# Expert weights in a ring of 19 places, and routing by eight-maxima instructions, in a hybrid layer with a mixture of experts

## The diff under test

The six slots become a ring of 19 places of one chunk each. One list gives the order of all 96 chunks (gate, gate, up, up of pass m, then down, down of pass m - 1); chunk n goes to place n mod 19, and is loaded when chunk n - 19 has been used. The memory for the 19th place comes from two small broadcast tables, which move into it. Gate and up are separate matmuls of 256 columns in every pass, each with its own completion semaphore. Routing uses VectorE's `max` and `max_index`, which give the eight largest values of a row and their indices, instead of chains of reductions and comparisons.

```diff
-SLOTS = 6
-TURNS = SLOTS // 2
+WEIGHTS = []
+for _m in range(PASSES + 1):
+    if _m < PASSES:
+        WEIGHTS += [("gate", 2 * _m), ("gate", 2 * _m + 1), ("up", 2 * _m), ("up", 2 * _m + 1)]
+    if _m >= 1:
+        WEIGHTS += [("down", 2 * _m - 2), ("down", 2 * _m - 1)]
...
+        ring = (places(expert0, 0, 3) + places(early, 0, 3) + places(early, 5 * CHUNK_FLOATS, 1)
+                + places(stream, 8448, 1) + places(mid, CHUNK_FLOATS, 2) + places(gates, 0, 3) + places(stream, 0, 2)
+                + places(early, 3 * CHUNK_FLOATS, 2) + places(mid, 3 * CHUNK_FLOATS, 1) + places(mid, 0, 1))
+        def load_chunk(eng, n):
+            kind, e = WEIGHTS[n]
+            load_into(eng, ring[n % RING], kind, e, place_in[n % RING])
+        def wait_chunk(eng, kind, e):
+            n = WEIGHTS.index((kind, e))
+            eng.wait_ge(place_in[n % RING], 16 * (n // RING + 1))
...
         def pass_up(...):
-            for k in range(KD):
-                for i in range(2):
-                    ins = pe.matmul(up[WIN * i:WIN * i + WIN, :].rearrange("p (m f) -> p m f", m=2),
-                                    xw[i][:, k, :], w_gate_up[slots[i]][:, :, k, :], start=(k == 0), stop=(k == KD - 1))
-            ins.then_inc(S["up_done"], 1)
+            for part, places_in, kind, done in ((0, gate_in, "gate", "gate_done"), (1, up_in, "up", "up_done")):
+                if loaded:
+                    wait_chunk(pe, kind, loaded[0])
+                    wait_chunk(pe, kind, loaded[1])
                 for k in range(KD):
                     for i in range(2):
                         ins = pe.matmul(up[WIN * i:WIN * i + WIN, D_EXPERT * part:D_EXPERT * (part + 1)],
+                                        xw[i][:, k, :], turned_in(places_in[i])[:, k, :], start=(k == 0), stop=(k == KD - 1))
+                ins.then_inc(S[done], 1)
...
@@ SyncE queue: what is loaded ahead @@
                     if n == 3:
-                        load_expert(sp, 0, 0)
+                        for j in range(3):
+                            load_chunk(sp, j)
                     if n == n_in + 2:
...
-                        load_expert(sp, 1, 1)
-                load_down(sp, 2, 2)
+                        sp.wait_ge(hx_ready, NU)
+                        for j in range(3, 6):
+                            load_chunk(sp, j)
+                for j in range(6, 8):
+                    load_chunk(sp, j)
                 sp.wait_ge(zg_ready, 12)
-                load_expert(sp, 3, 3)
-                load_gate_up(sp, 4, 4)
-                load_down(sp, 5, 5)
-                load_one(sp, 5, 5, 1)
+                for j in range(8, 15):
+                    load_chunk(sp, j)
                 sp.wait_ge(x1_ready, 4)
-                load_gate_up(sp, 2, 2)
+                for j in range(15, 17):
+                    load_chunk(sp, j)
                 sp.wait_ge(lg_done, 2)
-                load_down(sp, 4, 4)
+                load_chunk(sp, 17)
                 sp.wait_ge(ga_done, TT * KD // 2)
-                load_one(sp, 5, 5, 0)
+                load_chunk(sp, 18)
+                for n in range(RING, len(WEIGHTS)):
+                    kind, e = WEIGHTS[n - RING]
+                    m = e // 2
+                    if kind == "gate":
+                        sp.wait_ge(FAST["gate_done"], m + 1)
+                    elif kind == "up":
+                        sp.wait_ge(FAST["up_done"], m + 1)
+                    else:
+                        sp.wait_ge(FAST["down_done"], 2 * m + 2)
+                    load_chunk(sp, n)
...
@@ route(t) on VectorE @@
-                    link(dve.tensor_reduce(R["gm"], R["lg"][:, 0:GROUPS], AX_X, ALU.max))
+                    link(dve.max(R["gm"], R["lg"][:, EXPERTS:]))
...
-                    link(dve.scalar_tensor_tensor(out=R["g4"], in0=R["lg"][:, 0:GROUPS], scalar=R["gm"], in1=c("prig"),
-                                                  op0=ALU.is_equal, op1=ALU.mult))
-                    link(dve.tensor_reduce(R["gi"], R["g4"], AX_X, ALU.max))
+                    link(dve.max_index(R["gi"], R["gm"], R["lg"][:, EXPERTS:]))
...
-                    for j, hot in enumerate((R["o1"], R["o2"])):
-                        m, idx = R["m"][:, j:j + 1], R["i"][:, j:j + 1]
-                        link(dve.tensor_reduce(m, R["el"], AX_X, ALU.max))
-                        link(dve.scalar_tensor_tensor(out=hot, in0=R["el"], scalar=m, in1=c("pri"), op0=ALU.is_equal, op1=ALU.mult))
-                        link(dve.tensor_reduce(idx, hot, AX_X, ALU.max))
-                        link(dve.tensor_scalar(hot, c("pri"), idx, None, ALU.is_equal))
-                        if j == 0:
-                            link(dve.scalar_tensor_tensor(out=R["el"], in0=hot, scalar=3 * NEG, in1=R["el"], op0=ALU.mult, op1=ALU.add))
+                    link(dve.max(R["m"], R["el"]))
+                    link(dve.max_index(R["i"], R["m"], R["el"]))
```

More of the change, by code:

```diff
@@ L24 @@
 I32 = mybir.dt.int32
+U32 = mybir.dt.uint32
 ALU = mybir.AluOpType
@@ L54 @@
 COLS = PAIRS + TWIN
-SLOTS = 6
-TURNS = SLOTS // 2
 PASSES = EXPERTS // 2
+CHUNK_FLOATS = KD * D_EXPERT
 STEP, STEP_GENERAL = 2 * P, 2 * TWIN
@@ L68 @@
 for _name, _width in (("ident", 128), ("ones", 128), ("tri", 128), ("strict", 128), ("blocks", 128), ("eps", 1), ("slot", 1), ("slot_general", 1),
-                      ("mask_chunk", 256), ("mask_tri", 256), ("iota", PAIRS), ("pri", EXPERTS),
-                      ("prig", GROUPS), ("t5hot", 384)):
+                      ("mask_chunk", 256), ("mask_tri", 256), ("iota", PAIRS), ("t5hot", 384)):
     CONST[_name] = (_at, _at + _width)
@@ L98, in constants @@
     put("iota", np.arange(PAIRS)[None, :])
-    put("pri", EXPERTS - np.arange(EXPERTS)[None, :])
-    put("prig", GROUPS - np.arange(GROUPS)[None, :])
     put("eps", EPS)
@@ L160, in build_hybrid_layer @@
         expert0 = sb("expert0", [P, EXPERT_FLOATS])
-        stream = sb("stream", [P, 2 * 4096 + TT * WIDTH])
+        stream = sb("stream", [P, 2 * 4096 + 256 + CHUNK_FLOATS])
         small = sb("small", [64, P])
         par = sb("par", [P, 64])
-        bc_norm = sb("bc_norm", [P, WIDTH + C_DV])
         bc_small = sb("bc_small", [P, 8 + 4 + EXPERTS])
@@ L173, in build_hybrid_layer @@
         first_key = sb("first_key", [P, 1])
+        places_of = sb("places_of", [P, TT * 16], U32)
         st = sb("st", [P, 256])
@@ L222, in build_hybrid_layer, with places, turned_in, rows_in @@
         result = gates[:, 0:TT * D].rearrange("p (t d) -> p t d", t=TT)
[L224 to L229, removed]
+        def places(mem, at, n):
+            return [mem[:, at + CHUNK_FLOATS * j:at + CHUNK_FLOATS * (j + 1)] for j in range(n)]
+        ring = (places(expert0, 0, 3) + places(early, 0, 3) + places(early, 5 * CHUNK_FLOATS, 1)
+                + places(stream, 8448, 1) + places(mid, CHUNK_FLOATS, 2) + places(gates, 0, 3) + places(stream, 0, 2)
+                + places(early, 3 * CHUNK_FLOATS, 2) + places(mid, 3 * CHUNK_FLOATS, 1) + places(mid, 0, 1))
+        RING = len(ring)
+        def turned_in(place):
+            return place.rearrange("p (k f) -> p k f", k=KD)
+        def rows_in(place):
+            return place.rearrange("p (f d) -> p f d", d=D)
         def stat(at, n):
@@ L250, in build_hybrid_layer @@
         mm = [stat(106 + 32 * n, 2) for n in range(3)]
-        gc08 = bc_norm[:, WIDTH:WIDTH + C_DV]
-        ga = bc_norm[:, 0:WIDTH]
+        ga = stream[:, 9216:9216 + WIDTH]
+        gc08 = stream[:, 9216 + WIDTH:9216 + WIDTH + C_DV]
         NORM1, CONVW, CONVB, QKG = 0, 8, 40, 48
@@ L311, in build_hybrid_layer @@
         v_step, a_step = sem("v_step"), sem("a_step")
[L312 to L315, removed]
+        place_in = [sem(f"place_in{n}") for n in range(RING)]
         FAST, GENERAL = ({name: sem(f"{path}_{name}") for name in
-                          ("out_done", "out_ready", "xw_ready", "up_done", "sig_ready", "step", "hid_ready",
+                          ("out_done", "out_ready", "xw_ready", "gate_done", "up_done", "sig_ready", "step", "hid_ready",
                            "key_done", "hits_done", "sel_done", "hturn_done", "hturn_read",
@@ L406, in rt_of @@
             at, found = 384 * t, {}
-            for name, n in (("lg", GROUPS + EXPERTS), ("gm", 1), ("ngm", 1), ("g4", GROUPS), ("gi", 1), ("el", EXPERTS),
-                            ("m", 2), ("i", 2), ("o1", EXPERTS), ("o2", EXPERTS), ("both", 2 * EXPERTS),
+            for name, n in (("lg", EXPERTS + 8), ("gm", 8), ("ngm", 1), ("g4", GROUPS), ("el", EXPERTS),
+                            ("m", 8), ("o1", EXPERTS), ("o2", EXPERTS), ("both", 2 * EXPERTS),
                             ("d", 1), ("ge", GROUPS), ("gs", 1), ("e2", 1), ("w", 2), ("pos", 2), ("rank", 2),
@@ L412, in rt_of, with load_into, chunk_of @@
                 at += n
+            found["gi"], found["i"] = places_of[:, 16 * t:16 * t + 8], places_of[:, 16 * t + 8:16 * t + 16]
```

(95 more changed lines are left out.)

3 lines of the change are left out of this document (removed).

## The program it belongs to

```python
def hier_moe(h, w_group, b_group, w_router, b_router, w_gate, w_up, w_down):
    glog = t @ w_group + b_group                  # 4 groups
    g_idx = argmax(glog);  p_g = softmax(glog)[g_idx]
    elog = (t @ w_router + b_router).reshape(N, 4, 8)
    ep = softmax(elog[rows, g_idx])               # 8 experts of the chosen group
    top_p, top_i = top_k(ep, 2);  top_p /= sum(top_p)
    combine = sum_k one_hot(g_idx * 8 + top_i) * (p_g * top_p)
    for e in range(32):                           # gate, up 1024 x 256, down 256 x 1024
        he = silu(t @ w_gate[e]) * (t @ w_up[e])
        out = out + combine[:, e:e + 1] * (he @ w_down[e])
```

## The kernel as it stood

| what | value |
|---|---|
| time, median of 3 runs | 594.0 us (593.47 to 594.22) |
| the profiled execution's own time | 593.94 us |
| its span in the profile | 592.0 us |
| TensorE matmuls busy | 570.7 us, 96% |
| VectorE, ScalarE, GpSimd busy | 24%, 21%, 6% |
| moved from and to memory | 150.67 MB, mean 254 GB/s |
| transfers from 400 to 560 us | 420 GB/s, engines busy 1.01 |
| shares of the chain that ended last | TensorE 85%, SyncE's queue 6%, DMA 5% |
| mean granted clock of TensorE | 0.996 |

### Profiler output for the unedited kernel

The page is one execution under the profiler, slowest core; times in us unless marked ns, Lnnn a source line. Parts: engine busy times, 40 slices in busy tenths (PEclk is TensorE's granted clock), DMA queues, the critical chain, the costliest instruction groups (busy, mean ns, idle before and its releaser), DMA issues.

```text
span 592.0 us, 7453 instructions
## 1 busy us (share of the span) xinstructions
PE 570.7 (96%) x2874; PEld 350.8 (59%) x2874; DVE 140.7 (24%) x521; ACT 122.0 (21%) x311; POOL 38.1 (6%) x39
## 2 busy tenths in 40 slices
PE   4999999999999999999999999899999999998995
PEld 4875488678757888888888457533333333333441
DVE  2440202235441121100111136312122111211312
ACT  4101213336552221500100115011111111111111
POOL 0011700100100000000033000000000000000000
PEclk9999999999999999999999999899999999999999
DMA  8849444342144412443399915699999999999982
GB/s 279 282 144 374 142 142 143 142 143 89 54 143 142 143 60 83 143 142 143 143 370 348 420 72 209 252 373 421 418 420 420 420 420 418 423 419 421 418 368 76
DMA packets 41458, 150.67 MB, mean 254 GB/s; under 512 B 6300, under 2 KB 8780, under 8 KB 29004
## 3 DMA queue, kind: packets, MB, share of 16 engines
q1 hardware_dynamic: 40640, 149.26, 64.8%
q10 hardware_dynamic: 780, 0.89, 0.5%
HBM read 149.09 MB, written 1.05 MB: 254 GB/s over the span
## 4 chain that ended last, share of the span: by engine, by line
PE 85%; SPq 6%; DMA 5%; DVE 1%; ACT 0%; issue 0%; DVEq 0%; ACTq 0%
PE piece L1506 28%; PE piece L1487 9%; PE piece L1529 7%; PE sum_ps L466 6%; PE score L466 6%; PE piece L1564 5%; DMA early<-in_w_e_up_dram 4%; SPq L418 4%; PE score L533 3%; PE piece L551 3%; PE outT_ps L533 3%; SPq L427 2%; PE score L477 1%; PE turn_ps L1414 1%; PE score L1400 1%; PE sum_ps L1456 1%
## 5 line engine op out<-in xcount | busy, mean ns | idle before, releaser
L1506 PE MATMUL piece<-mid,stream 128*128 128x256 f32 x768 | 171.6, 382 | 0.3 <-DVE st L982 0.3
L1506 PEld LDWEIGHTS piece<-mid,stream 128*128 128x128 f32 x768 | 145.6, 192 | 22.1 <-issue 3.1
L1487 PE MATMUL piece<-stream,mid 128*128 128x512 f32 x128 | 57.1, 595 | 0.0
L1529 PE MATMUL piece<-mid,stream 128*128 128x256 f32 x192 | 41.6, 379 | 0.0
L1529 PEld LDWEIGHTS piece<-mid,stream 128*128 128x128 f32 x192 | 36.6, 190 | 4.9
L1487 PEld LDWEIGHTS piece<-stream,mid 128*128 128x128 f32 x128 | 23.8, 191 | 26.3 <-issue 26.2
L466 PE MATMUL sum_ps<-early,work 128*64 128x512 f32 x80 | 35.4, 595 | 2.1 <-DMA gates<-in_w_e_up_dram 1.6
L551 PE MATMUL piece<-work 64*128 64x512 f32 x60 | 29.7, 615 | 0.3 <-ACT work L542 0.3
L466 PE MATMUL score<-early,work 128*64 128x512 f32 x64 | 28.3, 596 | 0.0
L456 DVE COPY work<-stream 128x256 f32 x64 | 14.4, 289 | 38.8 <-issue 31.0
L542 ACT COPY work<-score 128x512 f32<-128x512 f32 x16 | 9.4, 586 | 61.3 <-PE score L533 61.3
(11 more groups left out here) (275 smaller groups left out, 801.6 us busy)
## 6 DMA issues: line engine op xcount, KB each, us to landing
stream<-in_w_in_dram SPq DMA_DIRECT2D x15, 2048.0 KB, 8.1
early<-in_w_e_gate_dram SPq DMA_DIRECT2D x11, 1024.0 KB, 14.6
early<-in_w_e_up_dram SPq DMA_DIRECT2D x11, 1024.0 KB, 17.6
early<-in_w_e_down_dram SPq DMA_DIRECT2D x11, 1024.0 KB, 19.6
mid<-in_w_e_down_dram SPq DMA_DIRECT2D x10, 1024.0 KB, 22.5
expert<-in_w_e_gate_dram SPq DMA_DIRECT2D x6, 1024.0 KB, 14.4
expert<-in_w_e_up_dram SPq DMA_DIRECT2D x6, 1024.0 KB, 18.3
expert<-in_w_e_down_dram SPq DMA_DIRECT2D x6, 1024.0 KB, 20.6
```

Of the source, the lines that this page charges most:

```text
L1487: ins = pe.matmul(ps[:, :], hT[:, k, P * n:P * n + P], w[:, k, :], start=(k == 0), stop=(k == KD - 1))
L1506: ins = pe.matmul(ps[:, SEQ * half:SEQ * half + SEQ], w[:, k, P * ch:P * ch + P], hT[:, k, :], start=(k == 0), stop=(k == KD - 1))
L1529: ins = pe.matmul(piece_ps[i % 2][:, SEQ * half:SEQ * half + SEQ], w[:, k, P * ch:P * ch + P], branchT[:, BRANCH_ORDER[j // 4], k, :], sta ...
```

## Timing with the edit

Run time stayed within half a per cent, down by 0.44%.

| | before | after |
|---|---|---|
| time, median of 7 runs each | 593.54 us (591.61 to 594.22) | 591.52 us (588.94 to 591.80) |
| ratio, 95% interval | | 0.9956, 0.9936 to 0.9975 |
| profiled execution, its own time | 593.94 us | 589.04 us |
| its span | 592.0 us | 587.1 us |
| shares of the chain: TensorE, SyncE's queue, DMA | 85%, 6%, 5% | 96%, 0%, 1% |

By the ratio the change makes the kernel 0.44% faster, 2.6 us at 594 us. A part of that may be chance: executions of one and the same kernel fall into two groups some 2 us apart, with a mean granted clock of TensorE of 0.994 to 0.996 (the low clock) or of 0.997 and more (the high clock). Of the 7 runs of the changed kernel 3 are at the high clock, and of the 7 runs before only one has a time of that group.

A forecast was written before the change was run, and what follows sets the result against it. The prediction took the expert weight transfers to set the end, by only 2.9 us more than TensorE's own work. Sum: 594.0 - 2.9 (idle) + 0.4 (split passes) - 0.3 (routing) = 591.2 us, range 589.8 to 593.0 us.

The forecast's parts named there:

- the last up weights land 3.8 us earlier: End of the expert stage: with transfers running further ahead, the final up weights arrive 3.8 us earlier, over 2.9 us of idle.
- The early return, priced at 1.3 us: Expert weight ring: gate place freed half a pass earlier closes the 385 to 390 us hole, 1.0 us, perhaps 0.3 us beside.
- the place, priced at 2.5 us: Expert weight ring: one chunk more loaded ahead of the first pass, 2.5 us less to wait for at 420 GB/s.
- 0.9 us of such slack: End of the expert stage: transfer gain of 3.8 us beyond the 2.9 us idle is lost, as TensorE becomes the limit.
- 2.9 us of idle time go: TensorE near the end: idle of 1.59 us from 535 us and 1.27 us from 565 us disappears, 2.9 us gained.
- 13 split passes cost 0.4 us: Expert passes on TensorE: one 512-column matmul becomes two of 256 in 13 passes, 0.03 us each, 0.4 us lost.
- The feared 0.3 us per pass: Rival, expert passes: 256-column matmuls behind a wait cost 0.3 us more each, 3.9 us over 13, ending 594.9 us; slower 0.05.
- routing gives 0.3 us: Routing: fewer VectorE steps remove at most 0.55 us of TensorE's weight load waiting; counted as 0.3 us gained.

## Looking back

### Why the prediction was right, and where its steps missed

The forecast was 591.2 us from 594.0 us, a gain of 2.8 us; 591.52 us was measured, beside 593.54 us for the kernel before in the same set, with a ratio of 0.9956 (0.9936 to 0.9975), a gain of 2.6 us. That the two gains agree within 0.2 us is in part luck. The terms as they were measured are 2.9 us of idle time gone and 0.5 us of longer passes, so 2.4 us. The runs of a kernel fall into two groups by TensorE's mean granted clock, 0.994 to 0.996 (called the low clock here) and 0.997 and more (the high clock), and at equal clock the gain is 2.0 us (593.63 to 591.58 us, low) and 2.6 us (591.59 to 589.04 us, high). The medians have more runs at the high clock after than before (3 of 7, against one time of that group in 7), which helps the changed kernel. The mechanism, transfers that end earlier until TensorE is the limit, is what the runs show.

**The cause.** The kernel's end was set by the transfers of the expert weights: TensorE had run ahead on weights loaded early, caught up with the transfers near the end, and idled there for 2.86 us, the last time until the last up weights landed at 568.09 us. The change brings the transfers to an end some 5 us earlier, counted from the first load that reuses memory, and TensorE's idle time there is 0. That the end of the transfers is the cause is shown by the kernel before with 7/8 of one 1 MB load left out and nothing else: its idle time fell to 0.91 us, and it took 1.9 us less than the kernel before at the low clock (591.85 against 593.77 us) and 2.1 us less at the high one (589.54 against 591.66 us).

**Which part of the change.** The 19th place is enough: with it, and gate places given back as late as before, TensorE never idled for weights near the end, and the kernel took 591.19 us at the low clock, where the kernel before took 593.63 us and the whole change 591.58 us. With 18 places and the early return it took 592.25 us and idled 0.95 us; with neither, 593.78 us and 1.88 us, no faster than before, though the separate matmuls, the order of the chunks and the routing were all in. The forecast had given both a price and said that together they were more than was needed, so that TensorE would be the limit again; it is, with 96% of the chain.

**Step: the last up weights land 3.8 us earlier.** Probably too small. The transfers from the first reused place on took 199 us before and 194 us after, 5.0 us less, read to about a microsecond. The early return, priced at 1.3 us, was worth 1.8 us of transfer at 18 places (198.1 to 196.3 us), and the place, priced at 2.5 us, 2.7 us at late return (198.1 to 195.4 us); neither difference is beyond the scale. It did not move the time, since all over 2.9 us lay behind TensorE's own work. The forecast left 0.9 us of such slack; the kernel with 18 places shows 1.3 us (2.2 us more transfer, 0.95 us of idle time), and the change itself 2.1 us (5.0 - 2.9).

**Step: 2.9 us of idle time go.** Right: 1.59 us between 535 and 540 us and 1.27 us between 565 and 570 us became 0.

**Step: 13 split passes cost 0.4 us.** About right. A pass from start to start took 12.94 us before, by these two rows of its chain,

```profile
458.02 7.02 PE sum_ps L466 x32
...
470.96 7.02 PE score L466 x32
```

and 12.98 us after (from 547.18 to 560.17 us, and the like in its neighbours), 0.04 us more, 0.5 us in 13. The feared 0.3 us per pass, which would have made the kernel slower, did not appear: 64 records of 256 columns took 7.06 us, and 32 of 512 took 7.02 us. The forecast gave that case 594.9 us; by its own terms it is 594.7 us (594.0 - 2.9 + 3.9 - 0.3).

**Step: routing gives 0.3 us.** Wrong, it gives nothing. The 0.55 us for which the weight load of the matmuls that count positions waited for VectorE was read as time on the path. But a 512-column matmul that the kernel runs only to keep the clock up (two records) stands ahead of them in TensorE's order, and they start when it is nearly done, with the old route and with the new. Timeline of before:

```profile
356.03 1.98 PE L1544 MATMUL outT_ps<-w_rt,mid 128*128 128x36 f32 x16
...
361.86 1.02 PE L1590 MATMUL sum_ps<-cst 128*128 128x512 f32 x2
...
362.72 0.30 PE L1573 MATMUL score<-work,cst 128*128 128x32 f32 x2
...
363.42 0.19 DVE L1206 CUSTOM_DVE_ANT_0 work<-work,score 128x32 f32<-128x32 f32 x1 [0.40 <-PE score L1574]
```

and of after:

```profile
355.61 1.98 PE L1533 MATMUL outT_ps<-w_rt,mid 128*128 128x36 f32 x16
...
361.44 1.02 PE L1579 MATMUL sum_ps<-cst 128*128 128x512 f32 x2
...
361.87 0.19 PEld L1562 LDWEIGHTS score<-work,cst 128*128 128x128 f32 x1 [0.24 <-issue]
362.30 0.30 PE L1562 MATMUL score<-work,cst 128*128 128x32 f32 x2
...
363.00 0.19 DVE L1197 CUSTOM_DVE_ANT_0 work<-work,score 128x32 f32<-128x32 f32 x1 [1.92 <-PE score L1563]
```

They start 6.69 us after the logits in both kernels (362.72 - 356.03 before, 362.30 - 355.61 after), 0.86 us after the 512-column matmul began. VectorE's shorter route went into a wait of 1.92 us for TensorE, where before it had waited 0.40 us. With the routing alone changed the kernel took 591.45 us at the high clock and 594.17 us at the low one, beside 591.66 and 593.77 us for the kernel before.

**What was not foreseen at all** is the spread: a kernel's runs fall into two groups about 2 us apart, which is as much as the change. The terms of the sum were not touched by it, since each was taken between rows of one stretch and not between two whole executions; the measured median was.

The rate on which the forecast rests held in every kernel, 419 to 420 GB/s over the stretch from 400 to 520 us. The Trainium skill (HBM Reference, section Specifications (TRN2)) gives about 358 GB/s as a core's share of its memory when both cores of a pair stream, and about 425 GB/s for a core streaming alone; this kernel runs on one core, and the trace, with 420 GB/s, agrees with the second. By the first figure of that page, as an estimate, a 1 MB chunk would take 2.9 us and not 2.5 us, and the transfers would have been the limit over many more passes.

What stays open: whether separate matmuls alone bring anything. In the kernel before with all passes split, the medians at equal clock were 0.4 and 0.7 us lower, but the ratio was 0.9994 (0.9976 to 1.0012), and its trace shows the same wait for the last up weights. Nor did a kernel run with 19 places and the merged matmuls of before, so whether the place alone, without separate matmuls, would have been enough is not shown.

### What to carry to other kernels

When transfers and compute have nearly the same rate, the stock that was loaded ahead decides when compute begins to wait, and each megabyte more of it is worth one megabyte's transfer time, but only until compute is the limit: read the total idle time before the end first, since no buffer can give back more. Here a 19th megabyte was worth 2.6 us without the early return (593.78 to 591.19 us at the low clock), and 0.7 us with it (592.25 to 591.58 us). The idle time noted before one instruction is not a gain if other work of the same engine, or of the next one, fills the place. And splitting an operation so that it can start on the first half of its data moves a wait, but brings no earlier end while the last piece lands as late as before.

### What the hardware showed that was not expected

TensorE's clock in the first pass differs between executions of one and the same kernel. Windows of before, each with its length, the busy time of TensorE, of its weight loads, of VectorE, ScalarE and GpSimd, TensorE's granted clock, the busy share of the DMA engines, and GB/s:

```profile
370.00:375.00 5.00, 3.46 (x20) 2.54 (x22) 2.60 (x19) 0.23 (x1) 0.00 (x0) 0.74 0.59 213
373.00:374.00 1.00, 1.00 (x8) 0.75 (x6) 0.00 (x0) 0.00 (x0) 0.00 (x0) 0.50 0.51 205
374.00:375.00 1.00, 1.00 (x7) 0.65 (x5) 0.00 (x0) 0.00 (x0) 0.00 (x0) 0.50 0.00 0
375.00:380.00 5.00, 5.00 (x46) 3.89 (x42) 0.00 (x0) 0.00 (x0) 0.00 (x0) 0.92 0.37 129
```

and of after:

```profile
370.00:375.00 5.00, 3.77 (x36) 3.07 (x38) 2.47 (x18) 0.00 (x0) 0.00 (x0) 1.00 0.55 206
375.00:380.00 5.00, 4.48 (x42) 3.15 (x40) 1.46 (x6) 0.38 (x1) 0.00 (x0) 1.00 0.77 295
```

TensorE had idled 2.19 us before the first pass in the one and 2.29 us in the other. In the one the clock was then granted at 0.50, the 1.2 GHz level, over 373 to 375 us, and the first 64 matmul records took 8.83 us; in the other it stayed at 2.4 GHz and they took 7.14 us. Of the eight kernels' traces four show the fall and 8.78 to 8.83 us, and four do not and have 7.14 us. Over the runs two groups stand apart by the mean granted clock: for the kernel before 593.63 us (23 runs) and 591.59 us (12 runs). The fall accounts for 1.7 us of the 2.0 us between them, and the grouping is not clean: one run at the high clock took 593.01 us. Which group an execution falls into was not explained, and the share differed between kernels, from 0 of 12 at the high clock (the change with 18 places) to 7 of 12 (routing alone). A difference of less than 2 us between medians of such a kernel has to be read at equal clock.
